# A hybrid decoder layer with 32 experts: expert rows scattered by token, routing by rank, and a reordered start and end

## The chip, the cores and the metric

The kernel runs on one core of one Trainium2 chip. The metric is the device time of one execution in microseconds. The core has five engines that run their own instruction streams and meet only at semaphores: TensorE (PE, matrix products), VectorE (DVE), ScalarE (ACT), GpSimd (POOL) and SyncE (SP). DMAs are issued from SP, ACT and POOL.

## What is computed

One decoder layer over 1024 tokens of width 1024, all float32:

```python
h = rms_norm(x, norm1_gain) * (1 + sc1) + sh1        # six modulation vectors from silu(c) @ w_ada
proj = h @ w_in                                      # 1024 x 2576
x = x + g1 * (concat(sgu_mixer(...), gla_mixer(...)) @ w_out)
h2 = rms_norm(x, norm2_gain) * (1 + sc2) + sh2
# router: best of 4 groups, best 2 of its 8 experts, gates by softmax
x = x + g2 * sum over the 2 chosen experts e of gate_e * ((silu(h2 @ w1[e]) * (h2 @ w3[e])) @ w2[e])
out = rms_norm(x, final_gain)
```

There are 32 experts with w1, w3 (1024 x 512) and w2 (512 x 1024). Each token goes to two of them, so there are 2048 pairs of token and expert.

## The kernel before

Products run in float32r by splitting each operand into a high and a low part: ACT makes the high part, DVE the low part (`low`, L1542), and PE adds three products (high x high, high x low, low x high).

**Stages.** (1) Start: DVE forms the modulation vectors from `w_ada` (`ada`, L1344), ACT takes the squares of the token tiles for the norm (`x_norm`, `x_norms_left`, L1019 to L1028), PE transposes the tiles, and the columns for q and k are made (`qk_columns`, L701). (2) The mixer. (3) The output projection, after which each tile of x and of the normed x goes to DRAM. (4) Routing on DVE (L1645 to L1736), with three products on PE. (5) A loop over expert blocks. (6) The combination of the two expert rows of each token, the final norm, and the output.

**Blocks.** A block is up to 128 tokens of one expert. Each of the 32 experts has one base block, and an expert with more than 128 tokens has extra blocks. With this data there are 3 extra blocks, so 35 blocks, numbered 0 to 34. `block_tokens` (`idx`) holds the token numbers of a block in one column; places without a token hold a number past the last token, and the gather skips them.

**The loop, by engine.** For block b, the engines run these steps, each in the written order:

- PE (`block_step`, L957): `up(b)` 48 products, `row_transposes(b+1)` of the gathered rows, `down(b-1)` 24 products, `hidden_transposes(b)`.
- ACT (L1236): silu(b), the transposed rows of b+1 modulated and made high, the high parts of w3 of b+1, of the hidden values of b, of w2 of b, `store(b-1)` (a DMA of 128 rows to `y_dram`, by block), the high part of w1 of b+2.
- DVE (L1762): `hidden(b)`, the low parts of w1, of the rows and of w3 of b+1, `hidden_low(b)`, `gated_rows(b-1)` (L1749: the result of `down(b-1)` times the gate rows g2, into `expert_out`, and then `dn_ev` counts up), the low part of w2 of b.
- POOL (`gather`, L613): for block b, wait until the transposes of block b-2 have read the buffer, copy a column of token numbers (L618), a second small operation that reads that copy (L620), and an indirect DMA that gathers the rows (L621). `token_rows` has two buffers.
- SP (`weights`, L521): weight halves of 1 MB, each when the low part of the same half has been made.

After the last block POOL gathers two rows per token from `y_dram` by slot number in 16 indirect DMAs (L648). ACT scales the first, DVE adds the second and x, ACT takes the squares, DVE normalizes, ACT stores.

```python
            with pool.Fori(1, NE // 2) as q:
                gather(2 * q, q, 0, False)
                gather(2 * q + 1, q, 1, False)
```

Of the kernel before, what the change touches and what calls it, by code (L numbers as in the profile page):

```python
# [30 lines left out]
P = 128  # L31
# [18 lines left out]
ABSENT = 2 * SEQ  # L50
# [3 lines left out]
def trunk(nc, x, c, w_ada, b_ada, norm1_gain, norm2_gain, w_in, a_v_gain, a_w_s, a_b_s, b_w_alpha,  # L54
# [4 lines left out]
    y_dram = nc.dram_tensor("expert_out_scratch", (NBLK * P, D), F32, kind="Internal").ap()  # L59

    ctx = ExitStack()
    with ctx:
# [55 lines left out]
        ioe = sb("ioe", [P, NE], I32)  # L118
        base1 = sb("base1", [P, NE])
# [3 lines left out]
        tokf = sb("token_id", [P, NT])  # L123
        gt1 = sb("gate_first", [P, NT])
        gt2 = sb("gate_second", [P, NT])
        sli = sb("slot_i", [P, 2, NT], I32)
        place_i = sb("place_i", [P, 2, NT], I32)
# [3 lines left out]
        iota_blk = sb("iota_blk", [P, NBLK])  # L131
        idx = sb("block_tokens", [P, NBLK], I32)
        idc = [sb("block_col0", [P, 1], I32), sb("block_col1", [P, 1], I32)]
# [58 lines left out]
        iota_i = prepared[:, 13 * D:13 * D + P + NBLK].bitcast(I32)  # L192
# [6 lines left out]
        xT = sb("rows_T", [P, KT, P])  # L199
        yb_last = xT[:, :, :].rearrange("p k t -> p (k t)")  # L200
# [8 lines left out]

        fx = big[:, 0:NT * D].rearrange("p (i n) -> p i n", i=NT)  # L210
        fy1 = [big[:, (NT + 2 * i) * D:(NT + 2 * i + 1) * D] for i in range(NT)]
# [30 lines left out]
        full1 = route(NT, NG, EPG)  # L242
        full2 = route(NT, NG, EPG)
        both = route(NT, NE)
        rank = route(NT, NE)
        rank2 = route(NT, NE)
        prev = route(NT, NE)
# [5 lines left out]
        cmpj = route(MAXEXTRA, NE)  # L253
        sl = route(2, NT)
# [3 lines left out]
        place = route(2, NT)  # L258
        first_slot = route(2, NT)
# [3 lines left out]
        block_token = route(2 * NT, NBLK)  # L263

        def bank(name):
# [3 lines left out]
                                              ("PJ0", "PJ1", "T0", "T1", "SC0", "SC1", "SC2", "OB")]  # L269
        T4 = [T0[:, :].rearrange("p (k t) -> p k t", k=4), T1[:, :].rearrange("p (k t) -> p k t", k=4)]  # L270
# [17 lines left out]
                    rows_flat[:, 0:EW].rearrange("p (k n) -> p k n", k=KT),  # L288
                    rows_flat[:, EW:2 * EW].rearrange("p (k n) -> p k n", k=KT)]
# [102 lines left out]
        idc_made = sem("idc_made")  # L392
        xg_in = [sem("xg_in0"), sem("xg_in1")]
# [9 lines left out]
        y_zero = sem("y_zero")  # L403
# [3 lines left out]
        y1_scaled = sem("y1_scaled")  # L407
# [35 lines left out]
        def _(sp):  # L443
# [28 lines left out]
            with nc.allow_non_contiguous_dma(reason="small constants"):  # L472
                sp.dma_start(w_a[:, :, :], win_v[:, :, C_A:P_IN]).then_inc(wa_in, 16)
                sp.dma_start(bal[:, :], b_b_alpha[0, :].rearrange("(c p) -> p c", p=P)).then_inc(const_in, 16)
                sp.dma_start(bsT[:, :], a_b_s[0, :, :].rearrange("h t -> t h")).then_inc(const_in, 16)
            sp.dma_start(wal[:, :], b_w_alpha[0, :, :]).then_inc(const_in, 16)
            sp.dma_start(ws_raw[:, :, :], a_w_s[0, :, :, :].rearrange("h t s -> t h s")).then_inc(const_in, 16)
            sp.dma_start(vgb, a_v_gain[0, :].partition_broadcast(P)).then_inc(const_in, 16)
            sp.dma_start(ogb, b_out_gain[0, :].partition_broadcast(P)).then_inc(const_in, 16)
            sp.wait_ge(ada_sum, N_EARLY)  # L480
            sp.dma_start(rows[:, 2:NT, :], x[0, 2 * P:NT * P, :].rearrange("(i p) n -> p i n", p=P)).then_inc(xa_in[2], 16)
# [39 lines left out]
            def weights(n, b, e, first=False):  # L521
                k = KT if n < 2 else FKT
                src = (w1, w3, w2)[n][0, e, :, :].rearrange("(p k) n -> p k n", k=k)
# [35 lines left out]
            weights(2, n_extra + NE - 1, e_last)  # L559

            sp.wait_ge(x1_out, 16 * NT)
            for n in range(3):
                sp.wait_ge(lo_made[n], 2 * n_extra + 2 * NE)
            sp.dma_start(fx, x1_dram.rearrange("(i p) n -> p i n", p=P)).then_inc(fx_in, 16)
            sp.wait_ge(out_out, 16 * NT)


        @block.gpsimd
# [1290 lines left out]
```

## Time and profile before

| | us |
|---|---|
| median of 3 runs | 1287.72 (1285.27 to 1288.31) |
| the profiled execution's own time | 1282.34 |
| its span, first to last instruction | 1280.6 |
| start of PE's transposes of block 2 | 623.55 |
| start of PE's transposes of block 34 | 1192.09 |
| PE busy over the span | 1113.2 (87%) |
| DVE / ACT / POOL busy | 950.6 / 843.2 / 202.1 |

In the rows further below, each line of a timeline has the start, the duration, the engine, the line of the kernel, the operation with its output and inputs, and how many such instructions were merged; in brackets stands how long the engine was idle before it and who released it. L12 is line 12 of the kernel before.

### The profile page before, as it was taken

How to read it: one execution, taken by the hardware profiler on the slowest of the kernel's cores; microseconds unless marked ns; L12 is line 12 of the kernel's file. 1: busy time of each engine (PE TensorE's matmuls, PEld its weight loads, DVE VectorE, ACT ScalarE, POOL GpSimd, SP SyncE). 2: the span in 40 equal slices, each digit the busy share in tenths (PEclk: the TensorE clock that was granted, in tenths of full speed). 3: DMA queues.
4: the chain of work that ended last, by engine and by line, in shares of the span. 5: the costliest groups of instructions: out<-in, count | busy, mean ns of one | idle time of the engine just before them, and what ended most of it. 6: DMA issues, size and time to landing. Idle time of an engine off the chain costs nothing.

```text
span 1280.6 us, 15717 instructions
## 1 busy us (share of the span) xinstructions
PE 1113.2 (87%) x5468; PEld 933.1 (73%) x5468; DVE 950.6 (74%) x1239; ACT 843.2 (66%) x1103; POOL 202.1 (16%) x158
## 2 busy tenths in 40 slices
PE   0599999999898999836999999999999999999920
PEld 0489877778777778725788888888888888888810
DVE  5664366552556475683899999999999999999738
ACT  2522456688931125503999889998898988989626
POOL 1020000000000000001133322333223332230022
PEclk9989999899998899856999999999999999999965
DMA  9672101003173643531899999999999999999667
GB/s 348 210 198 67 67 1 67 1 2 132 66 250 125 216 186 159 207 122 47 313 401 400 417 391 404 398 396 402 396 393 400 394 395 398 386 391 388 248 253 304
DMA packets 77583, 330.92 MB, mean 258 GB/s; under 512 B 13522, under 2 KB 14050, under 8 KB 50660
## 3 DMA queue, kind: packets, MB, share of 16 engines
q1 hardware_dynamic: 59732, 278.41, 56.6%
q0 software_dynamic: 10608, 29.37, 7.0%
q10 hardware_dynamic: 7200, 22.58, 4.3%
q8 instruction: 25, 0.41, 0.1%
q14 instruction: 18, 0.15, 0.0%
HBM read 300.97 MB, written 39.32 MB: 266 GB/s over the span
## 4 chain that ended last, share of the span: by engine, by line
PE 73%; DVE 13%; ACT 7%; DMA 4%; issue 3%; ACTq 0%; POOL 0%; DVEq 0%; POOLq 0%
PE SC L915 15%; PE PJ L729 13%; PE PJ L927 10%; PE PJ L928 10%; PE PJ L932 10%; PE PJ L707 3%; PE T L907 3%; DMA mixer_work<-in_w_ada 2%; DVE mix_gain_rows L1357 1%; DVE ada_sums L1357 1%; PE SC L939 1%; PE SC L698 1%; PE OB L819 1%; PE SC L753 1%; DVE gate_rows L1357 1%
## 5 line engine op out<-in xcount | busy, mean ns | idle before, releaser
L1547 DVE TENSOR_TENSOR expert_weights_low<-expert_weights,expert_weights_high 128x2048 fp32r<-128x2048 f32 x210 | 470.9, 2283 | 10.4 <-ACT expert_weights_high L1207 10.4
L1207 ACT ACTIVATE expert_weights_high<-expert_weights 128x2048 fp32r<-128x2048 f32 x210 | 389.7, 1906 | 45.6 <-DVE expert_out L1755 33.9
L927 PE MATMUL PJ<-expert_weights_high,rows_T_high 128*128 128x512 f32 x560 | 223.8, 400 | 6.7 <-ACT rows_T_high L1219 6.7
L928 PE MATMUL PJ<-expert_weights_low,rows_T_high 128*128 128x512 f32 x560 | 220.6, 394 | 0.0
L932 PE MATMUL PJ<-expert_weights_high,rows_T_low 128*128 128x512 f32 x560 | 138.6, 390 | 0.0
L927 PEld LDWEIGHTS PJ<-expert_weights_high,rows_T_high 128*128 128x128 f32 x560 | 107.0, 191 | 28.8 <-ACT rows_T_high L1219 7.3
L1215 ACT ACTIVATE rows_T<-T,sh,a 128x128 f32<-128x128 f32 x280 | 101.4, 467 | 38.9 <-PE T L907 38.8
L928 PEld LDWEIGHTS PJ<-expert_weights_low,rows_T_high 128*128 128x128 f32 x560 | 106.7, 191 | 21.6
L932 PEld LDWEIGHTS PJ<-expert_weights_high,rows_T_low 128*128 128x128 f32 x560 | 105.1, 188 | 21.8
L915 PE MATMUL SC<-expert_weights_high,hidden_T_high 128*128 128x512 f32 x280 | 113.4, 405 | 7.0 <-DVE expert_weights_low L1547 7.0
L915 PE MATMUL SC<-expert_weights_high,hidden_T_low 128*128 128x512 f32 x280 | 110.5, 395 | 0.0
L915 PE MATMUL SC<-expert_weights_low,hidden_T_high 128*128 128x512 f32 x280 | 110.3, 394 | 0.0
L621 POOL DMA_INDIRECT token_rows<-xn_scratch,block_col x35 | 94.3, 2693 | 7.3 <-issue 2.4
L618 POOL COPY block_col<-block_tokens 128x1 int32 (+1 forms) x35 | 6.2, 178 | 560.8 <-PE T L907 401.7
L729 PE MATMUL PJ<-even_weights_high,token_cols_high 128*128 128x512 f32 x192 | 81.6, 425 | 3.9 <-DVE even_weights_low L1414 3.9
L729 PE MATMUL PJ<-odd_weights_high,token_cols_high 128*128 128x512 f32 x192 | 79.4, 413 | 0.8 <-ACT mixer_rows L1053 0.8
L729 PE MATMUL PJ<-even_weights_low,token_cols_high 128*128 128x512 f32 x192 | 77.7, 405 | 0.0
L729 PE MATMUL PJ<-even_weights_high,token_cols_low 128*128 128x512 f32 x192 | 77.4, 403 | 0.0
L729 PE MATMUL PJ<-odd_weights_low,token_cols_high 128*128 128x512 f32 x192 | 76.3, 397 | 0.0
L729 PE MATMUL PJ<-odd_weights_high,token_cols_low 128*128 128x512 f32 x192 | 76.1, 397 | 0.0
L620 POOL TENSOR_TENSOR block_col_copy<-block_col 128x1 int32<-128x1 int32 x35 | 68.1, 1947 | 3.0
L915 PEld LDWEIGHTS SC<-expert_weights_high,hidden_T_high 128*128 128x128 f32 x280 | 53.4, 191 | 17.7 <-DVE expert_weights_low L1547 7.6
(299 smaller groups left out, 1894.8 us busy)
## 6 DMA issues: line engine op xcount, KB each, us to landing
expert_weights<-in_w SPq DMA_DIRECT2D x210, 1024.0 KB, 7.5
expert_out_scratch<-expert_out ACTq DMA_DIRECT2D x34, 512.0 KB, 7.9
mixer_work<-in_w_ada SPq DMA_DIRECT2D x8, 2048.0 KB, 8.8
expert_out_scratch<-zeros POOLq DMA_DIRECT2D x4, 2048.0 KB, 15.6
even_weights<-in_w_in SPq DMA_DIRECT2D x6, 1024.0 KB, 7.3
mixer_rows<-in_w_ada SPq DMA_DIRECT2D x2, 2048.0 KB, 18.3
odd_weights<-in_w_in SPq DMA_DIRECT2D x4, 1024.0 KB, 10.7
mixer_rows<-in_x POOLq DMA_DIRECT2D x8, 512.0 KB, 4.2
```

What stands on the lines that cost most here:

```text
L620: g.tensor_tensor(idp[:, :], idc[par][:, :], idc[par][:, :], ALU.add)
L621: pool.indirect_dma_start(out=xr[par], out_offset=None, in_=xn2_dram, in_offset=bass.IndirectOffsetOnAxis(ap=idc[par][:, 0:1], axis=0), bo ...
L707: last = mm(QK[m // 2][:, m % 2, :], lhs, rhs, start=(k == 0 and j == 0), stop=(k == KT - 1 and j == 2))
L729: last = mm(acc[:, :], lhs[:, k, :], rhs, start=(k == 0 and j == 0), stop=(k == KT - 1 and j == 2))
L907: last = tp(T4[k // 4][:, k % 4, :], cols[:, k, :], ident[:, :])
L915: last = mm(acc[:, :], lhs[:, k, :], rhs[:, k, cols], start=(k == 0 and m == 0), stop=(k == k_tiles - 1 and m == 2))
L927: mm(acc[:, :], x_hi[:, k, :], hi[:, k, :], start=(k == 0), stop=False)
L928: mm(acc[:, :], x_hi[:, k, :], lo[:, k, :], start=False, stop=False)
L932: last = mm(acc[:, :], x_lo[:, k, :], hi[:, k, :], start=False, stop=(k == KT - 1))
L1207: f(w_hi[:, n, half], raw[:, n, half], ACT.Copy).then_inc(hi_made[n], 1)
L1215: last = f(xT[:, k, :], T4[k // 4][:, k % 4, :], ACT.Identity, scale=a2[:, k:k + 1], bias=sh2[:, k:k + 1])
L1547: tt(w_lo[:, n, half], raw[:, n, half], w_hi[:, n, half].bitcast(F32), ALU.subtract).then_inc(lo_made[n], 1)
```

## The change

The diff has some 1000 lines. These are its parts.

**Rows scattered by token.** `y_dram` holds 2048 rows, two per token (row 2t for the first expert of token t, 2t+1 for the second), and no longer one row per place of a block. A second table `row` holds for each place of a block the row it goes to. ACT's `store` is gone; POOL scatters instead, in the same stream as its gathers:

```diff
+            def scatter(b, r, par, first=False, rows_of=None, done=None):
+                col = rwc[par if done is None else 2 + par]
+                if r is not None and not first:
+                    pool.wait_ge(y_out[par], 16 * r)
+                g.tensor_copy(col[:, :], row[:, bass.ds(b, 1)]).then_inc(rwc_made, 1)
+                pool.wait_ge(rwc_made, b + 1)
+                pool.wait_ge(dn_ev, b + 1)
+                g.tensor_tensor(idp[:, :], col[:, :], col[:, :], ALU.add)
+                pool.indirect_dma_start(out=y_dram, out_offset=bass.IndirectOffsetOnAxis(ap=col[:, 0:1], axis=0),
+                                        in_=yb[par] if rows_of is None else rows_of, in_offset=None,
+                                        bounds_check=2 * SEQ - 1, oob_is_err=False
+                                        ).then_inc(y_out[par] if done is None else done, 16)
...
-            gather(0, 0, 0, True)
-            gather(1, 0, 1, True)
-            with pool.Fori(1, NE // 2) as q:
-                gather(2 * q, q, 0, False)
-                gather(2 * q + 1, q, 1, False)
+            gather(0, 0, 0, idx[:, 0:1])
+            gather(1, 0, 1, idx[:, 1:2])
+            gather(2, 1, 0)
+            scatter(0, 0, 0, first=True)
+            gather(3, 1, 1)
+            scatter(1, 0, 1, first=True)
+            with pool.Fori(2, NE // 2) as q:
+                gather(2 * q, q, 0)
+                scatter(2 * q - 2, q - 1, 0)
+                gather(2 * q + 1, q, 1)
+                scatter(2 * q - 1, q - 1, 1)
...
-                                gather(2 * q + par + NE, q + NE // 2, par, False)
+                                gather(2 * q + par + NE, q + NE // 2, par)
+                                scatter(2 * q + par + NE - 2, q + NE // 2 - 1, par)
```

The four DMAs of 2 MB that cleared part of `y_dram` during the start are gone.

**Routing.** The 24 and 8 small one-hot products become five with 4-D operands. The prefix over tiles is one scan, its sum over the 128 tokens is added by a second product into the same bank, and the base blocks' table is indexed by the rank within the expert alone (16 products of 32 columns). What concerns the extra blocks (counts, places, their own 16 products into another bank) and the gate values moves behind it, among the steps of block 0:

```diff
-            for i in range(NT):
-                for oh, dst in ((oh1, full1), (oh2, full2), (t8, both.rearrange("p i (g e) -> p i g e", g=NG))):
-                    last = tt(dst[:, i, :, :], ...)
+            tt(both.rearrange("p (g e) i -> p i g e", g=NG), by_group(ohg), by_expert(t8), ALU.mult).then_inc(both_made, 1)
+            dve.wait_ge(both_made, 1)
+            v.tensor_tensor_scan(prevf[:, 1:n], bothf[:, 0:n - 1], resetf[:, 1:n], 0.0, ALU.add, ALU.mult).then_inc(both_made, 1)
...
+            for m in range(2 * NT):
+                ts(place_hot[:, m, :], iota_slot[:, :], rank[:, m:m + 1], None, ALU.is_equal).then_inc(slots_made, 1)
...
+            low(0, 0, (1,))
+            low(1, 0)
...
+            extra_counts()
+            modulate_first_rows()
+            extra_blocks()
             rows_low(0)
+            extra_places()
+            gates()
             low(0, 1)
```

The low parts of the first weights stand behind the last token tile's transposes and behind the table. The rows of block 0 are modulated half by ACT and half by DVE, and the rows of block 1 are transposed ahead of `up(0)`.

**Start.** ACT's first exponential waits for `c` alone; two of the early pieces of `w_ada` land elsewhere, so that the tiles 2 to 7 of x are loaded without waiting for four pieces of the modulation; ACT takes their squares in two portions between its other steps; DVE makes half of one low part after the first modulated tile; PE does two column products before it transposes tile 2.

```diff
             hT_high(0)
+            for i in (2, 3, 4):
+                squares(i)
             take_alow(0)
             hT_high(1)
             take_alow(1)
+            for i in (5, 6, 7):
+                squares(i)
             x_norms_left()
```

**End.** The last block's w2 goes into the buffer of w1, so its load and split don't wait for the block before. After the last scatter SP loads both rows of each token tile in one plain DMA of 1 MB. PE adds x (by the identity) and the first row (by a diagonal of gates) in PSUM, DVE adds the second in two instructions per tile.

```diff
-            weights(2, n_extra + NE - 1, e_last)
+            weights(0, n_extra + NE, e_last, matrix=2)
...
+            sp.wait_ge(experts_left, 3)
+            sp.wait_ge(y_last_out, 32)
+            token_rows = y_dram.rearrange("(t j) n -> t (j n)", j=2)
+            for i in range(NT):
+                sp.dma_start(fy[i], token_rows[i * P:(i + 1) * P, :]).then_inc(y_in[i], 16)
...
-                link(stt(fy1[i], fy2[i], gt2[:, i:i + 1], fy1[i], ALU.mult, ALU.add))
-                tt(fy1[i], fy1[i], fx[:, i, :], ALU.add).then_inc(x2_made, 1)
+                for hf in range(2):
+                    cols = slice(hf * HALF, (hf + 1) * HALF)
+                    last = stt(fy1[i][:, cols], fy2[i][:, cols], gt2[:, i:i + 1], SUMS[i % 4][hf][:, :], ALU.mult, ALU.add)
+                last.then_inc(x2_made, 1)
```

## Rows read from the trace of the kernel before

**Rows 1.** The page, chain that ended last: share of the span by engine.
```profile
PE 73%; DVE 13%; ACT 7%; DMA 4%; issue 3%; ACTq 0%; POOL 0%; DVEq 0%; POOLq 0%
```
**Rows 2.** Stretches: length, busy (count) of PE, PEld, DVE, ACT, POOL, granted clock, DMA, GB/s.
```profile
550.30:580.80 30.50, 9.14 (x36) 8.08 (x36) 28.34 (x131) 0.44 (x2) 0.02 (x1) 0.50 0.17 63
...
861.30:879.05 17.75, 17.75 (x87) 14.88 (x86) 16.81 (x12) 15.96 (x18) 5.28 (x4) 1.00 0.99 396
1192.10:1237.60 45.50, 32.44 (x137) 26.11 (x135) 25.25 (x20) 17.72 (x22) 0.00 (x0) 0.87 0.59 229
1237.60:1280.60 43.00, 0.00 (x0) 0.00 (x0) 30.57 (x32) 21.68 (x33) 16.22 (x16) 0.50 0.78 293
```
**Rows 3.** Timeline, one period of the loop, from the transposes of block 16.
```profile
872.29 1.05 PE L907 MATMUL T<-ident,token_rows 128*128 128x128 f32 x8
...
873.59 0.18 POOL L618 COPY block_col<-block_tokens 128x1 int32 x1 [12.24 <-PE T L907]
...
873.72 4.48 DVE L1547 TENSOR_TENSOR expert_weights_low<-expert_weights,expert_weights_high 128x2048 fp32r<-128x2048 f32 x2
873.85 2.21 POOL L620 TENSOR_TENSOR block_col_copy<-block_col 128x1 int32<-128x1 int32 x1
...
876.20 2.92 POOL L621 DMA_INDIRECT token_rows<-xn_scratch,block_col  x1
...
884.86 0.68 DVE L1755 TENSOR_TENSOR expert_out<-SC,gate_rows 128x512 f32<-128x512 f32 x1
...
885.46 4.48 DVE L1547 TENSOR_TENSOR expert_weights_low<-expert_weights,expert_weights_high 128x2048 fp32r<-128x2048 f32 x2
...
890.05 1.05 PE L907 MATMUL T<-ident,token_rows 128*128 128x128 f32 x8
```
**Rows 4.** The lines L620 and L621: duration ns min/median/max; DMA landing after its issue.
```profile
L620 POOL TENSOR_TENSOR block_col_copy<-block_col x35: 185/2206/2283, 581.0 to 1158.1; 128x1 int32<-128x1 int32 x35
L621 POOL DMA_INDIRECT token_rows<-xn_scratch,block_col x35: 1032/2915/2918, 581.8 to 1158.8; - x35
DMA to landing us min/median/max: 3.3/10.3/11.6
```
**Rows 5.** Timeline of POOL, the first and the fourth gather.
```profile
581.83 1.09 POOL L621 DMA_INDIRECT token_rows<-xn_scratch,block_col  x1 [0.59 <-issue]
...
608.24 1.03 POOL L621 DMA_INDIRECT token_rows<-xn_scratch,block_col  x1 [0.78 <-issue]
```
**Rows 6.** DMA issues of 608 to 622 us: KB each, us to landing.
```profile
token_rows<-xn_scratch,block_col POOLq DMA_INDIRECT x1, 6.3
```
**Rows 7.** Timeline of PE: transposes of blocks 0, 2 and 34.
```profile
586.39 1.94 PE L907 MATMUL T<-ident,token_rows 128*128 128x128 f32 x8 [7.18 <-DMA token_rows<-xn_scratch,block_col]
...
623.55 1.05 PE L907 MATMUL T<-ident,token_rows 128*128 128x128 f32 x8
...
1192.09 1.05 PE L907 MATMUL T<-ident,token_rows 128*128 128x128 f32 x8
```
**Rows 8.** Timeline of the start.
```profile
12.31 0.21 ACT L1017 ACTIVATE c_exp<-c_cols 128x8 f32<-128x8 f32 x1 [5.06 <-DMA b_ada_cols<-in_b_ada]
...
55.01 1.04 ACT L1027 ACTIVATE unused_squares<-mixer_rows 128x1024 bf16<-128x1024 f32 x1
...
65.20 6.32 DVE L1392 TENSOR_SCALAR mixer_rows<-mixer_rows,rs 128x1024 f32<-128x1024 f32 x6 [10.11 <-ACT rs L1004]
```
**Rows 9.** The chain in order of time, around tile 2: start, us, what.
```profile
76.31 5.75 PE PJ L707 x48
```
**Rows 10.** The page, DMA issues: KB each, median us to landing.
```profile
early_ada_weights<-in_w_ada SPq DMA_DIRECT2D x1, 2048.0 KB, 9.5
```
**Rows 11.** Timeline of routing.
```profile
543.53 2.63 DVE L1534 TENSOR_SCALAR mixer_work<-T,a,sh 128x128 f32<-128x128 f32 x8
...
556.37 2.54 DVE L1675 TENSOR_TENSOR route_tiles<-route_tiles 128x32 f32<-128x32 f32 x24
...
572.14 7.06 PE L896 MATMUL SC<-route_tiles 128*128 128x48 f32 x32 [11.10 <-DVE route_tiles L1722]
```

More of the change, by code:

```diff
@@ L49 @@
 BIG = 1e30
-ABSENT = 2 * SEQ
+ABSENT = 4 * SEQ
 (A_QI, A_KD, A_L64, A_L32, A_QD, A_KG) = range(6)
@@ L402, in trunk @@
         dn_ev = sem("dn_ev")
-        y_zero = sem("y_zero")
+        y_in = [sem("y_in%d" % i) for i in range(NT)]
         y_out = [sem("y_out0"), sem("y_out1")]
@@ L940, in hidden_transposes, with down @@
                 last.then_inc(hidT_mm, 1)
-            def down(b, first=False):
+            def down(b, first=False, slot=2):
                 pe.wait_ge(hidT_ev, b + 1)
-                pe.wait_ge(lo_made[2], 2 * b + 2)
+                pe.wait_ge(lo_made[slot], 2 * b + 2 if slot else 2 * b + 4)
                 if not first:
@@ L1007, in _ @@
             act.dma_start(cT[:, :], c.rearrange("a (p k) -> (a p) k", k=KT)).then_inc(norms_in, 16)
+            act.wait_ge(norms_in, 16)
+            act.wait_ge(consts_made, 1)
+            f(cE[:, :], cT[:, :], ACT.Exp, scale=-1.0).then_inc(act_done, 1)
+            chain.n += 1
             act.dma_start(gain1[:, :], norm1_gain.rearrange("a (p k) -> (a p) k", k=KT)).then_inc(norms_in, 16)
@@ L1013, in _ @@
                                  ).then_inc(norms_in, 16)
-            act.wait_ge(norms_in, 16 * 7)
-            act.wait_ge(consts_made, 1)
-            f(cE[:, :], cT[:, :], ACT.Exp, scale=-1.0).then_inc(act_done, 1)
-            chain.n += 1
             def x_norm(i):
@@ L1213, in rows_high @@
                     act.wait_ge(x_lo_made, b)
-                for k in range(KT):
+                for k in range(k_tiles):
                     last = f(xT[:, k, :], T4[k // 4][:, k % 4, :], ACT.Identity, scale=a2[:, k:k + 1],
@@ L1242, in block_step @@
                 high(2, b, first)
-                if not first:
-                    store(b - 1, 1 - par)
                 if nxt2:
@@ new lines, in _ @@
+            ranks = SC0[:, 0:n].rearrange("p (e i) -> p i e", e=NE)
+            for j in range(2):
+                last = tt(chosen[:, j * NT:(j + 1) * NT, :], full[:, j * NT:(j + 1) * NT, :], ranks, ALU.mult)
+            link(last)
+            link(v.tensor_reduce(rank, chosen, AX.X, ALU.add))
+            for j in range(2):
+                dve.wait_ge(xn2_out[j], 16 * NT // 2)
+            for m in range(2 * NT):
+                ts(place_hot[:, m, :], iota_slot[:, :], rank[:, m:m + 1], None, ALU.is_equal).then_inc(slots_made, 1)
@@ L1739, in rows_low, with modulate_first_rows @@
+            def modulate_first_rows():
+                dve.wait_ge(xg_mm, 1)
+                for k in range(KT // 2, KT):
+                    last = ts(xT[:, k, :], T4[k // 4][:, k % 4, :], a2[:, k:k + 1], sh2[:, k:k + 1], ALU.mult, ALU.add)
+                last.then_inc(rows_split, 1)
             def rows_low(b):
```

432 lines of the change are left out of this document (229 added, 203 removed).

## The prediction

> **What bounds the kernel now.** I read the chain that ended last first: 73% of the span is PE [rows 1]. The windows by stage say where: in a period of the loop, 17.75 us, PE is busy for all of it, DVE for 16.81 and ACT for 15.96, POOL for only 5.28 [rows 2]. From the transposes of block 2 to those of block 34 PE takes 1192.09 - 623.55 = 568.54 us [rows 7], 32 periods of 17.77 us. So 44% of the time is a loop in which PE never waits, and what touches the loop is multiplied by 32. Start, routing and end are chains with PE mostly idle or at half clock; there a gain is a gain once.
>
> **The loop.** The views to read are the timeline of one period and the two POOL lines. Call T(n) the start of PE's transposes of block n. At T(16) = 872.29 PE has read one of the two buffers, POOL goes on at 873.59 and gathers block 18, which PE needs only at the next-but-one transposes; POOL had waited 12.24 us for that moment [rows 3]. A gather has over a period of slack now, and that is the cover which its cost has: copy 0.18, small operation 2.2, issue 2.9, landing 10.3 us after the issue began (medians) [rows 3, 4].
>
> The change puts `scatter(n-2)` in POOL's stream between `gather(n)` and `gather(n+1)`, and the scatter waits for `dn_ev`, that is for `gated_rows(n-2)` on DVE. DVE does those last but one in its step, after the low parts of w3 and of the hidden values. With n = 16: the gated rows of block 14 end at 884.86 + 0.68 = 885.54, 13.25 us after T(16) and 4.5 us before T(17) at 890.05 [rows 3]; behind them come `scatter(14)` and then `gather(17)`, whose rows T(17) needs. PE is in order as well: `down(15)`, and with it the next gated rows, stand behind T(17). A ring is closed that was open before: transposes, gated rows, scatter, gather, transposes. Its length takes the place of the 17.77 us wherever it is longer.
>
> Its terms, from one T to the next:
> - T to the end of the gated rows: 13.25 us warm [rows 3]. With PE idle before each T it will be at half clock: after an idle of 7.18 us the transposes of block 0 took 1.94 us instead of 1.05 [rows 7]. That puts 0.9 us on it: 14.2.
> - The scatter: its small operation and its issue. DVE starts the low part of w2 right behind the gated rows (4.48 us, two instructions) [rows 3], and beside such work POOL's small operation took 2.2 and the issue 2.9; without it 0.19 and 1.03 [rows 3 to 5]. The low part is always there at this moment, so 2.2 + 2.9 + 0.2 for gaps = 5.3.
> - The gather: copy 0.18, small operation 0.19, gaps of 0.1 and 0.6 [rows 3 to 5]: 1.1. By then DVE is through with w2 (4.4 us after the gated rows) and waits for the silu of the next block, so I take the prices without DVE.
> - Landing: 3.3 at least, 10.3 in the full loop, and 6.3 for the fourth gather, which ran with weights loading part of the time and DVE idle [rows 4 to 6]. The slower loop is like the last: 6.3.
>
> Sum 14.2 + 5.3 + 1.1 + 6.3 = 26.9 us, against 17.77: 9.1 us per period. PE's own work from T to the end of the next `up` is 17.8 us, some 20 with the cold part, so PE idles 6 to 7 us ahead of each T, which fits the half clock assumed. All other steps (w1 of the next block on ACT and DVE, silu, hidden) end before 26.9. Intervals concerned: T(2) to T(34), since already `gather(3)` stands behind `scatter(0)`: 32 x 9.1 = +291 us.
>
> Ends of this cost. Cheapest: warm T, nothing held by DVE, the shortest landing: 13.25 + (0.1 + 0.19 + 0.6 + 1.03) + (0.28 + 0.19 + 0.6) + 3.3 = 19.5, +1.8 per period, +56 us. Dearest: the gather held too and landing as in the full loop: 14.2 + 5.3 + (0.28 + 2.2 + 0.15) + 10.3 = 32.4, +14.7, +469 us. I take the middle, since DVE's low part beside the scatter is certain and beside the gather is not.
>
> That POOL is held by DVE is the rows' statement (2.2 against 0.19 and 2.9 against 1.03 [rows 4, 5]). The Trainium skill, SBUF — State Buffer, section "Who interferes with whom", says that a VectorE tensor_tensor with two SBUF inputs holds up GpSimd's reads, but infers that it leaves descriptor generation alone. The first half fits the rows; by the second the scatter's issue would take 1.03 and the time would come out 32 x 1.9 = 61 us lower. The trace has 2.9 beside exactly such instructions, so I go by it.
>
> ACT's store and its wait go away; PE bounds the loop and not ACT, so this is worth nothing. Fewer bytes are written (only real rows), also nothing, since DMA is not what PE waits for.
>
> **Start.** ACT's first exponential sat 5.06 us waiting for the last small load, and DVE's modulation sums, which run without a gap, hang on it [rows 8]. The first piece of w_ada, issued at 0.8, lands 9.5 later [rows 10], so about 4.7 us are gained there. Next, DVE idles 10.11 us until 65.20 for the norms of tiles 2 to 7, while ACT takes six squares, 1.04 each and 0.2 for reading the sum [rows 8]; they now lie in ACT's waits for PE, of which about 3 us are free, so the norms come 2.9 further forward. Two of the four column products, 5.75 a pair [rows 9], run before tile 2's transposes instead of behind them; half of that shows, as DVE's scaling of the six tiles (6.32 [rows 8]) is late next. Together -10; between -4 (x lands late) and -13.
>
> **Routing.** The low part ahead of the last modulated tile goes behind it; DVE came to that tile only at 543.53 [rows 11], and by the 4.5 us of such a pair [rows 3], half of which now comes before the last logits, routing starts 2.5 us earlier. The window from there to `block_tokens` is 30.5 us with DVE busy for 28.3 [rows 2]. In it 24 small products of 2.54 us [rows 11] become one of about 0.45, eight of the same kind one, and the counts, prefix sums and slots become two products, a reduction and the wait for PE: I count 10 us to the first `place_hot`, where DVE had 21. The table stays at 7 us: 16 products at half clock, 7.06 [rows 11], with DVE ahead of PE. With two instructions behind, 10.2 + 7.3 + 0.6 = 18.1 against 30.5, -12. The first gather's copy is gone (-0.5), and in block 0 the moved extras fill DVE's gaps and block 1's transposes come sooner, with 16 more products on PE: -2. In all -17, between -10 and -20.
>
> **End.** Before, 45.5 us from T(34) to the last rows in DRAM and 43.0 from there to the end [rows 2]. The last w2 no longer waits for the low part of the one before: from T(34) 20.3 to the end of `up`, 5.5 for `down(33)`, 2.2 for the hidden values, 1.3 gated rows, 5.5 `down(34)`, 1.3 gated rows, 1.9 scatter, 3.3 landing [rows 4, 5], 41. Then 8.4 MB of rows and 4.2 MB of output at about 396 GB/s [rows 2] are 32 us, partly beside the 10 us of arithmetic and store behind the last tile: 37 instead of 43. Together -10, between -15 and 0 (if PE's float32 products run at half clock).
>
> **Sum.** 1282.3 (the profiled execution) + 291 - 10 - 17 - 10 = 1537. That execution stands 5.4 us under the median of the runs, so 1542 on the scale of the median.
>
> **Rivals.**
> 1. The loop is closed but cheap: POOL runs between DVE's instructions, rows land in under 5 us. Speaks for it: the shortest landing of 3.3; against it: the median of 2.9 for the issue shows that the long price is the rule. A period of 19.5 to 24, 1307 to 1450; 15%.
> 2. The gather pays the loop's full prices, since the weight loads are queued just then and the low part of w1 of the next block comes beside it. A period above 31, 1675 to 1720; 8%.
> 3. The other side: the gather is not on the path. If the rows of a block land within 4.5 us of the gated rows' end, PE keeps its 17.77 and only the gains count: 1287.7 - 37 = 1251. It decides at 4.5 us; scatter and gather at their very cheapest take 6.3. So this needs the gated rows earlier by 1.8 us or more in each period, which nothing in DVE's order gives. 6%, and 1% for landing within 0.3% of before.
>
> My forecast, a period of 24 to 31 us, has 70%. The range: 24 us is 1288 - 37 + 199 = 1450, 31 us is 1288 - 37 + 423 = 1674; I give 1440 to 1670. A change of 0.3% (4 us) is what a measurement can tell from none. Faster 6%, same 1%, slower 93%.
>
> **What would show it.** PE's transposes of block 3 and later should wait 5 to 9 us each for the DMA `token_rows<-xn_scratch`, POOL's column copy for the gather should no longer wait for PE, and POOL's scatter should wait for DVE's `expert_out`; distance of T's near 27 us; granted clock in the loop clearly under 1.00; DMA share well under 0.99. Start of routing some 12 us earlier, `block_tokens` about 18 us behind the last logits. It is wrong if the distance of T's is 17.8, or if PE waits for something else there.

## The result, and the profile after

The changed kernel takes 1573.56 us (median of 4 runs, 1569.28 to 1581.72) beside 1286.9 us for the kernel before: 1.2238 times as long, 95% interval 1.221 to 1.2267. The forecast was 1542, range 1440 to 1670. The profiled execution has a span of 1572.5 us and its own time is 1574.23 us.

The page of the changed kernel: the chain that ended last by engine and by line, and three groups (line, engine, operation, tiles, count, then busy time and mean ns, then idle time before and its releaser).

```profile
PE 30%; DMA 19%; DVE 16%; ACT 14%; issue 12%; POOL 8%; POOLq 1%; SPq 0%; DVEq 0%; ACTq 0%
...
L946 PE MATMUL T<-ident,token_rows 128*128 128x128 f32 x280 | 68.0, 421 | 264.0 <-DMA token_rows<-xn_scratch,block_col 250.7
...
L640 POOL TENSOR_TENSOR block_col_copy<-row_col 128x1 int32<-128x1 int32 x35 | 69.6, 1988 | 671.6 <-DVE expert_out L1849 656.5
```

The gather's line, from its issue to its landing:

```profile
DMA to landing us min/median/max: 3.4/6.9/11.3
```

PE had 73% of the chain [rows 1]; now a DMA, DVE, ACT, POOL and bare issue time share it, which is the look of a ring through several engines. PE sits 264.0 us ahead of its transposes, 250.7 of them for the gather, and POOL's scatter waits for DVE's `expert_out`. The gather lands 6.9 us after its issue in the median, where it was 10.3 [rows 4].

One period of the loop, from the timeline (start, us, engine, line, what, idle before):

```profile
891.26 1.97 PE L946 MATMUL T<-ident,token_rows 128*128 128x128 f32 x8 [10.79 <-DMA token_rows<-xn_scratch,block_col]
...
904.72 0.68 DVE L1849 TENSOR_TENSOR expert_out<-SC,gate_rows 128x512 f32<-128x512 f32 x1
905.32 4.49 DVE L1611 TENSOR_TENSOR expert_weights_low<-expert_weights,expert_weights_high 128x2048 fp32r<-128x2048 f32 x2
905.56 2.10 POOL L640 TENSOR_TENSOR block_col_copy<-row_col 128x1 int32<-128x1 int32 x1 [21.49 <-DVE expert_out L1849]
907.81 2.90 POOL L641 DMA_INDIRECT expert_out_scratch<-expert_out,row_col  x1 [0.15 <-issue]
910.71 0.19 POOL L623 COPY block_col<-block_tokens 128x1 int32 x1
910.99 0.19 POOL L625 TENSOR_TENSOR block_col_copy<-block_col 128x1 int32<-128x1 int32 x1
911.68 1.04 POOL L627 DMA_INDIRECT token_rows<-xn_scratch,block_col  x1 [0.51 <-issue]
...
918.63 1.97 PE L946 MATMUL T<-ident,token_rows 128*128 128x128 f32 x8 [7.54 <-DMA token_rows<-xn_scratch,block_col]
```

And nearly the same stretch as a window (length, busy time and count of PE, PEld, DVE, ACT, POOL, then granted clock, DMA share, GB/s):

```profile
893.00:920.00 27.00, 19.46 (x85) 15.97 (x84) 17.01 (x11) 15.98 (x17) 8.38 (x6) 0.88 0.61 208
```

It reads as a ring: transposes at 891.26, gated rows done at 905.40, scatter done at 910.71, gather's DMA instruction begun at 911.68, rows there for the transposes at 918.63. Against [rows 3] the gather's column copy no longer waits for PE. In the window PE is busy for 19.46 of 27 us, clock 0.88, DMA share 0.61, where all three were full [rows 2].

T(2) is now at 603.75 and T(34) at 1494.25: 890.5 us against 568.54, or 32 periods of 27.83 us (26.1 to 30.9). Over this stretch the granted clock is 0.86 and the DMA share 0.69. Before the loop 19.8 us are gained (T(2) was at 623.55), behind it 10.2 (78.25 us from T(34) to the end against 88.5). 322.0 - 19.8 - 10.2 = 292 us, the difference of the two spans (1572.5 - 1280.6).

### The profile page after: what moved, and what is told of

It reads as the page before. It is cut to its first block, busy times and chain, and to the rows that moved or that the text cites. A ratio compares the mean times of both kernels' runs of the same rounds, so it can differ in the third digit from the quotient of the medians.

```text
span 1572.5 us, 15889 instructions
## 1 busy us (share of the span) xinstructions
PE 1218.6 (77%) x5566; PEld 999.6 (64%) x5566; DVE 944.1 (60%) x1197; ACT 836.0 (53%) x1100; POOL 278.5 (18%) x237
## 4 chain that ended last, share of the span: by engine, by line
PE 30%; DMA 19%; DVE 16%; ACT 14%; issue 12%; POOL 8%; POOLq 1%; SPq 0%; DVEq 0%; ACTq 0%
DMA token_rows<-xn_scratch,block_col 15%; PE PJ L751 11%; POOL expert_out_scratch L641 6%; ACT rows_T L1288 6%; DVE expert_weights_low L1611 5%; PE T L946 4%; ACT expert_weights_high L1280 4%; PE PJ L729 1%; DVE hidden_T_low L1853 1%; PE SC L954 1%; DVE expert_out L1849 1%; DVE expert_out L1848 1%; DMA mixer_work<-in_w_ada 1%; POOL block_col_copy L640 1%; PE OB L841 1%
## 5 line engine op out<-in xcount | busy, mean ns | idle before, releaser
L1611 DVE TENSOR_TENSOR expert_weights_low<-expert_weights,expert_weights_high 128x2048 fp32r<-128x2048 f32 x210 | 471.3, 2287 | 19.8 <-ACT expert_weights_high L1280 19.8
L946 PE MATMUL T<-ident,token_rows 128*128 128x128 f32 x280 | 68.0, 421 | 264.0 <-DMA token_rows<-xn_scratch,block_col 250.7
L946 PEld LDWEIGHTS T<-ident,token_rows 128*128 128x128 f32 x280 | 54.4, 219 | 278.1 <-DMA token_rows<-xn_scratch,block_col 264.2
L1835 DVE TENSOR_TENSOR rows_T_low<-rows_T,rows_T_high 128x1024 fp32r<-128x1024 f32 x35 | 42.9, 1225 | 259.1 <-ACT rows_T_high L1304 259.1
L640 POOL TENSOR_TENSOR block_col_copy<-row_col 128x1 int32<-128x1 int32 x35 | 69.6, 1988 | 671.6 <-DVE expert_out L1849 656.5
L954 PE MATMUL SC<-expert_weights_high,hidden_T_high 128*128 128x512 f32 x280 | 133.4, 477 | 2.7 <-DVE token_rows L1907 2.7
L954 PE MATMUL SC<-expert_weights_low,hidden_T_high 128*128 128x512 f32 x280 | 125.7, 449 | 0.0
L954 PE MATMUL SC<-expert_weights_high,hidden_T_low 128*128 128x512 f32 x280 | 123.5, 441 | 0.0
L641 POOL DMA_INDIRECT expert_out_scratch<-expert_out,row_col x33 | 95.5, 2893 | 5.1 <-issue 5.1
```

The lines of the kernel that those rows point to most:

```text
L640: g.tensor_tensor(idp[:, :], col[:, :], col[:, :], ALU.add)
L641: pool.indirect_dma_start(out=y_dram, out_offset=bass.IndirectOffsetOnAxis(ap=col[:, 0:1], axis=0), in_=yb[par] if rows_of is None else ro ...
L946: last = tp(T4[k // 4][:, k % 4, :], cols[:, k, :], ident[:, :])
L954: last = mm(acc[:, :], lhs[:, k, :], rhs[:, k, cols], start=(k == 0 and m == 0), stop=(k == k_tiles - 1 and m == 2))
L1611: tt(w_lo[:, n, half], raw[:, n, half], w_hi[:, n, half].bitcast(F32), ALU.subtract).then_inc(lo_made[n], 1)
L1835: tt(x_lo[:, :, :], xT[:, :, :], x_hi[:, :, :].bitcast(F32), ALU.subtract).then_inc(x_lo_made, 1)
```

## Experiments

Eight kernels were run. The four terms of the ring, each a mean over the 31 periods from T(3) to T(34) read from the timelines of PE, DVE and POOL, are the common measure:

| us | T to gated rows done | scatter | gather issued | landing, to next T | period |
|---|---|---|---|---|---|
| changed kernel | 14.13 | 5.30 | 2.03 | 6.27 | 27.73 |
| e2, only the wait, in the kernel before | 14.13 | none | 5.64 | 7.43 | 27.20 |
| e3, low part of w2 later | 17.32 | 1.91 | 2.04 | 3.75 | 25.02 |
| e4, gated rows earlier | 9.86 | 5.30 | 5.36 | 7.17 | 27.68 |
| e5, half the weight bytes | 14.11 | 5.30 | 2.02 | 3.81 | 25.24 |
| e6, e4 and column ahead | 10.16 | 5.31 | 3.12 | 7.98 | 26.57 |

T is the start of PE's transposes, as in the prediction. Here a column starts where the one before ends, so "gather issued" reaches to the end of the DMA instruction and "landing" starts there.

### The ring opened: the scatter one block later

```diff
-            scatter(0, 0, 0, first=True)
             gather(3, 1, 1)
+            scatter(0, 0, 0, first=True)
+            gather(4, 2, 0)
             scatter(1, 0, 1, first=True)
-            with pool.Fori(2, NE // 2) as q:
+            gather(5, 2, 1)
+            scatter(2, 1, 0)
+            with pool.Fori(3, NE // 2) as q:
                 gather(2 * q, q, 0)
-                scatter(2 * q - 2, q - 1, 0)
+                scatter(2 * q - 3, q - 2, 1)
                 gather(2 * q + 1, q, 1)
-                scatter(2 * q - 1, q - 1, 1)
+                scatter(2 * q - 2, q - 1, 0)
...
```

The same scatters, waits and operations, with every scatter behind one more gather, in the extra blocks too.

> The changed kernel, with each scatter one place later in POOL's stream (gather(n), scatter(n-3) instead of scatter(n-2)); nothing else differs. Theory (the ring transposes, gated rows, scatter, gather, transposes sets the period of 27.9 us): the gather no longer stands behind gated rows that end 4.5 us before it is needed, it has a period more; the period falls back to PE's 17.77 us, so 1573.6 - 32 x 10.1 = 1251 us (1245 to 1260). Rival A (POOL's scatter work or the scattered writes themselves slow the loop): the time stays over 1500. Rival B (part of it): ACT, DVE or the DMA become late in a loop with scatters, a period of 18.5 to 20, 1275 to 1320.

Measured: 1247.9 us (1247.38 to 1249.52), ratio to before 0.9706 (0.9658 to 0.9754). The window of the loop:

```profile
610.00:1160.00 550.00, 550.00 (x2604) 461.34 (x2603) 521.03 (x342) 495.08 (x528) 298.00 (x186) 1.00 0.99 381
```

One period of POOL in the timeline:

```profile
970.24 2.10 POOL L640 TENSOR_TENSOR block_col_copy<-row_col 128x1 int32<-128x1 int32 x1 [7.45 <-DVE expert_out L1858]
972.49 2.90 POOL L641 DMA_INDIRECT expert_out_scratch<-expert_out,row_col  x1 [0.15 <-issue]
975.40 0.20 POOL L623 COPY block_col<-block_tokens 128x1 int32 x1
...
976.37 2.86 POOL L627 DMA_INDIRECT token_rows<-xn_scratch,block_col  x1 [0.51 <-issue]
```

PE is busy for all of it again, all distances of T's are 17.76 us. POOL still waits 7.45 us for the gated rows and pays the full prices, but each gather now has a period of slack. The whole loss is thus the order of two steps on POOL, and everything else in the change together gains 37.5 us by the medians (1285.38 for the kernel before, measured beside it, less 1247.9).

### The ring alone, in the kernel before

```diff
-            def gather(b, r, par, first):
+            def gather(b, r, par, first, ring=True):
                 if not first:
+                    if ring:
+                        pool.wait_ge(dn_ev, b - 2)
...
-            with pool.Fori(1, NE // 2) as q:
+            gather(2, 1, 0, False, ring=False)
+            gather(3, 1, 1, False)
+            with pool.Fori(2, NE // 2) as q:
                 gather(2 * q, q, 0, False)
```

> The kernel before, with one thing added: from block 3 on, POOL's gather(n) also waits until the gated rows of block n-3 are made. No scatter, no other part of the change. Theory (ring): 14.1 to the end of the gated rows, 0.4 copy, 2.2 small operation held by the low part of w2, 8.8 to 10.3 from the issue (held as well) to the landing: a period of 25.7 to 27.2, 32 times 7.9 to 9.4, so 1540 to 1590 us. Rival (it is the scatter's own work on POOL and in the DMA queues that costs the time, not the order): 1287, no change.

Measured: 1587.82 us (1584.04 to 1593.37), ratio 1.236 (1.2295 to 1.2425). This kernel has no scatter on POOL; only the wait for the gated rows was added to its gathers. The chain by engine:

```profile
PE 27%; DMA 20%; DVE 20%; ACT 15%; issue 12%; POOL 5%; POOLq 0%; ACTq 0%; DVEq 0%
```

POOL and PE in one period of the timeline:

```profile
879.45 1.83 POOL L620 COPY block_col<-block_tokens 128x1 int32 x1 [21.30 <-DVE expert_out L1759]
881.36 2.12 POOL L622 TENSOR_TENSOR block_col_copy<-block_col 128x1 int32<-128x1 int32 x1
883.63 1.04 POOL L623 DMA_INDIRECT token_rows<-xn_scratch,block_col  x1
893.14 1.97 PE L911 MATMUL T<-ident,token_rows 128*128 128x128 f32 x8 [8.66 <-DMA token_rows<-xn_scratch,block_col]
```

The period is 27.17 us over all 32 intervals. The wait alone makes the loss; the scatter's own 5.3 us are not added to it, since without the scatter the gather's two small operations come to lie beside DVE's low part of w2 instead (1.83 and 2.12 us in place of 0.19 each).

### The low part of w2 behind the next `hidden`

```diff
             def block_step(b, r, par, first=False, nxt=True, fresh=False):
                 hidden(b, first)
+                if not first:
+                    low(2, b - 1)
                 if nxt:
...
                     gated_rows(b - 1, r - 1 + par, 1 - par, fresh)
-                low(2, b)
```

> The changed kernel, with DVE's low part of w2 of block b moved behind hidden(b+1), so that DVE is idle while POOL scatters and gathers. Theory (ring, and POOL held by DVE's low part): the scatter costs 0.1+0.2+0.6+1.0 = 1.9 instead of 5.3, so the period is 24.4 with the landing unchanged, 1573.6 - 32 x 3.4 = 1463; the loads of w2 and w1 then also come later than the gather, and with a landing of 4.5 instead of 7.4 it would be 21.5 and 1370. So 1370 to 1470. Rival (the ring holds, but POOL's 5.3 us are its own and not DVE's hold): over 1530.

Measured: 1484.96 us (1482.99 to 1487.99), ratio 1.155 (1.1491 to 1.161): 89 us less than the changed kernel, 15 us above the end of the expected range. POOL and PE in one period:

```profile
967.70 0.69 DVE L1849 TENSOR_TENSOR expert_out<-SC,gate_rows 128x512 f32<-128x512 f32 x1
968.54 0.19 POOL L640 TENSOR_TENSOR block_col_copy<-row_col 128x1 int32<-128x1 int32 x1 [20.91 <-DVE expert_out L1849]
969.28 1.03 POOL L641 DMA_INDIRECT expert_out_scratch<-expert_out,row_col  x1 [0.56 <-issue]
...
971.29 1.04 POOL L627 DMA_INDIRECT token_rows<-xn_scratch,block_col  x1 [0.50 <-issue]
976.58 1.16 PE L946 MATMUL T<-ident,token_rows 128*128 128x128 f32 x8 [1.26 <-DMA token_rows<-xn_scratch,block_col]
...
981.14 0.79 PE L954 MATMUL SC<-expert_weights_high,hidden_T_high 128*128 128x512 f32 x1 [3.40 <-DVE expert_weights_low L1611]
```

With DVE idle the scatter costs 1.91 instead of 5.30: that POOL is held by DVE is shown. The landing fell by 2.5 too. But PE's `down` now waits 3.40 us for the low part of w2, and the gated rows come 3.2 us later. That is what the expectation left out: the saving on one term was in part lost on another.

### The gated rows ahead of w3's low part

```diff
                     rows_low(b + 1)
+                    if not first:
+                        gated_rows(b - 1, r - 1 + par, 1 - par, fresh)
                     low(1, b + 1)
                 hidden_low(b)
...
-                else:
-                    gated_rows(b - 1, r - 1 + par, 1 - par, fresh)
                 low(2, b)
```

> The changed kernel, with DVE's gated rows of block b-1 ahead of the low part of w3 of b+1 instead of behind it and the hidden values. Theory (ring): the gated rows then end about 10.3 us after the transposes (down(b-1) ends at 9.0 with part of it at half clock) instead of 14.1; the scatter is held by the low part of w3 as it was by that of w2, so 3.8 us less per period, 1573.6 - 32 x 3.8 = 1452 (1430 to 1480). Rival (the term before the scatter isn't in the ring): 1574.

Measured: 1566.18 us (1562.52 to 1567.49), ratio 1.2181 (1.2121 to 1.2241). The theory's 1452 missed by 114 us. The time lies near the rival's 1574, but not for its reason: the term ahead of the scatter did fall. The timeline says what happened:

```profile
968.62 4.48 DVE L1611 TENSOR_TENSOR expert_weights_low<-expert_weights,expert_weights_high 128x2048 fp32r<-128x2048 f32 x2
968.86 2.10 POOL L640 TENSOR_TENSOR block_col_copy<-row_col 128x1 int32<-128x1 int32 x1 [16.92 <-DVE expert_out L1849]
971.11 2.88 POOL L641 DMA_INDIRECT expert_out_scratch<-expert_out,row_col  x1 [0.15 <-issue]
973.62 4.48 DVE L1611 TENSOR_TENSOR expert_weights_low<-expert_weights,expert_weights_high 128x2048 fp32r<-128x2048 f32 x2
974.00 1.95 POOL L623 COPY block_col<-block_tokens 128x1 int32 x1
976.03 2.13 POOL L625 TENSOR_TENSOR block_col_copy<-block_col 128x1 int32<-128x1 int32 x1
978.30 1.05 POOL L627 DMA_INDIRECT token_rows<-xn_scratch,block_col  x1
```

The gated rows did come 4.3 us sooner. But DVE now has two pairs of low products behind them instead of one, with little between, so the gather is held as well: +3.3, and +0.9 on the landing. In the changed kernel the gather was cheap only because the scatter had outlasted DVE's pair.

The rows show when POOL gets through. A pair of 4.48 us is two instructions of 2.24. POOL's first small operation ends at 970.96, DVE's first half at 970.86; the copy ends at 975.95 and the sum at 978.16, the halves of the second pair at 975.86 and 978.10. Each POOL operation ended 0.06 to 0.10 us after a DVE instruction did.

### The weight loads with half of their bytes

```diff
                     ks = slice(h * k // 2, (h + 1) * k // 2)
+                    if not first:
+                        ks = slice(h * k // 2, h * k // 2 + k // 4)
                     sp.dma_start(dst[:, ks, :], src[:, ks, :]).then_inc(raw_in[n][h], 16)
```

> The changed kernel, but from block 1 on every weight load of the loop carries half of its bytes (the other half of each tile keeps what it held, so the products are of stale weights); all waits and instructions stay. Theory: the ring is as predicted and its fourth term, the landing of the gather (6.9 us median, 7.4 by what is left of the 27.86 us period), is long because the gather shares the DMA engines with the weight loads. With half of their bytes it falls towards the 3.4 us that the shortest landing took, some 3 us for each of 32 periods: 1574 - 96 = 1478 us (1450 to 1510), period 24.8. Rival: the landing is the gather's own (128 rows of 4 KB through a software queue) and the loads do not matter: 1560 to 1574. Second rival: the loads are themselves on the path, so that every period loses more than the landing does: under 1440.

Measured: 1484.15 us (1481.52 to 1488.28), ratio 1.153 (1.1493 to 1.1568). The products are of stale weights here, so only the times count. The time is as expected, and the table shows where it comes from: three terms stay within 0.02 us, the landing alone goes from 6.27 to 3.81. The DMA issues on this kernel's page, weight loads and gather (KB each, median us to landing):

```profile
expert_weights<-in_w SPq DMA_DIRECT2D x204, 512.0 KB, 4.6
...
token_rows<-xn_scratch,block_col POOLq DMA_INDIRECT x33, 4.8
```

4.8 us from issue to landing in place of 6.9. So the half of the weight bytes that was left out had cost 2.5 us of each period's landing, 79 us of the loop. What the other half still costs was not measured.

### The gated rows earlier, and the gather's column made ahead

```diff
+            def gather_column(b, r, par):
+                pool.wait_ge(xg_mm, b - 1)
+                pool.wait_ge(xg_in[par], 16 * r)
+                g.tensor_copy(idc[par][:, :], idx[:, bass.ds(b, 1)]).then_inc(idc_made, 1)
+                pool.wait_ge(idc_made, b - 1)
+                g.tensor_tensor(idq[:, :], idc[par][:, :], idc[par][:, :], ALU.add)
...
                 pool.wait_ge(rwc_made, b + 1)
+                if column_of is not None:
+                    gather_column(*column_of)
                 pool.wait_ge(dn_ev, b + 1)
```

> The kernel with the gated rows ahead of low(1) (1566 us), and the gather's two small operations (copy of the column, sum with itself) moved ahead of the scatter's wait for the gated rows. In its trace before this edit the gated rows end 9.3 us after the transposes instead of 14.1, but the gather is issued 10.6 us later instead of 7.3, because its two small operations now lie beside VectorE's products and take 1.95 and 2.13 us instead of 0.19. Theory: a GpSimd instruction that touches SBUF gets in only when the running VectorE tensor_tensor ends, and the part of an indirect DMA behind that (0.97 us) runs beside the next one. Then the gather's DMA instruction, now 4.3 us earlier, lies inside VectorE's pair and takes up to 2.9 us itself: net 2.5 us for each of 32 periods, 1566 - 80 = 1486 us (1465 to 1510), period 24.8. Rival: the whole DMA instruction is held for as long as VectorE runs: it cannot end before the pair does (978.1), and the gain is under 0.3 us a period: 1555 to 1566. Second rival: what is won is lost in the landing, since an earlier gather meets more weight loads: 1530 to 1555.

(`idq` is a second scratch column, so that the two sums write different places.)

Measured: 1530.8 us (1524.41 to 1534.16), ratio 1.1888 (1.1842 to 1.1933), above the theory's range (to 1510) and at the lower edge of its second rival's (1530 to 1555). DVE and POOL:

```profile
965.50 4.48 DVE L1623 TENSOR_TENSOR expert_weights_low<-expert_weights,expert_weights_high 128x2048 fp32r<-128x2048 f32 x2
...
966.19 2.49 POOL L632 DMA_INDIRECT token_rows<-xn_scratch,block_col  x1 [0.31 <-issue]
```

The gather's DMA instruction ends at 968.68: 0.94 us behind the end of DVE's first half (967.74) and 1.3 us before the pair is through (969.98). So it is held until the running DVE instruction ends, and its last 0.9 us, nearly all of what it takes alone (1.0), run beside the next one; the first rival, that the whole instruction is held for as long as DVE runs, falls. The term "gather issued" fell by 2.24 us as the theory said (2.5). Of that, 0.8 went to the landing and 0.3 to the gated rows, so 1.1 per period is left. The theory's step that failed is that the landing would stay as it was. Why the landing grows when the gather comes earlier is not settled: that it meets more of the weight loads fits e5, but no run here separates the two.

### The first gathers with no weight load beside them

Edit to the kernel with the scatter one block later (which e8 has too):

```diff
+            sp.wait_ge(lo_made[0], 1)
+            sp.wait_ge(xg_in[0], 16)
+            sp.wait_ge(xg_in[1], 16)
             weights(0, 1, 1)
             weights(1, 1, 1)
```

> The kernel with the scatter one block later (1248 us), and the weight loads of block 1 held until the first two gathers have landed. Theory: the first gather took 10.7 us to land instead of 4.4 only because three 1 MB weight loads were released with it; alone it takes 3.4 to 4.5, block 0's transposes come 6 us earlier, and 5 of them reach the end: 1243 us (1240 to 1245), ratio to the kernel with the scatter later 0.996. Rival: the held loads of block 1 are late in their turn (1.5 MB behind each other at 7 to 8 us each) and take it all back: 1246 to 1252.

Measured: 1241.51 us (1239.69 to 1244.66, 5 runs), ratio to before 0.9647 (0.9621 to 0.9673). PE's transposes of block 0 in the timeline:

```profile
564.32 1.94 PE L958 MATMUL T<-ident,token_rows 128*128 128x128 f32 x8 [6.97 <-DMA token_rows<-xn_scratch,block_tokens]
```

The first two gathers among the DMA issues of 555 to 575 us:

```profile
token_rows<-xn_scratch,block_tokens POOLq DMA_INDIRECT x2, 5.6
```

The same two gathers took 9.2 in the kernel without the edit and 10.7 in the changed kernel. The time is in the expected range, but the theory's 6 us for block 0 did not come: T(0) is at 564.32 instead of 565.98, 1.7 us earlier. T(1) and T(2) are 3.1 us earlier (T(2) 598.50 against 601.63), and the span is 3.1 us shorter. The medians of the two kernels stand 6 us apart, but they were taken on different chips, and the intervals of their ratios to the kernel before overlap. The median is 3.5% below the kernel before, the lowest of the study.

### The router product of tile 6 ahead of tile 7's transposes

```diff
-            norm_transposes(NT - 1)
             logits(NT - 2)
+            norm_transposes(NT - 1)
             logits(NT - 1)
```

> As the one before, and TensorE does the router product of tile 6 ahead of the transposes of tile 7. Theory: the routing does not start earlier than it does because VectorE's write of tile 7 into the one buffer waits for that product (idle 5.40 us before 535.40, the product 3.46 us long behind the transposes); ahead of them it lies in TensorE's idle time of 3.58 us, so the write starts 3 us earlier: 1240 us (1237 to 1243). Rival: the product only pushes the transposes of tile 7 back by its own length and nothing is won: as the one before within 1 us.

Measured: 1243.22 us (1241.99 to 1246.99, 5 runs), ratio 0.9673 (0.9645 to 0.97): no gain to be told, as the rival said, though not by its mechanism. Routing did start 4.1 us earlier (its first reduction at 538.56 against 542.66 in e7), so it is shown that DVE's write waited for this product. But 2.4 of these 4.1 us are lost again in the table product, which takes 7.03 us where e7 has 4.60:

```profile
548.64 7.03 PE L938 MATMUL SC<-route_tiles 128*128 128x32 f32 x32 [1.18 <-DVE route_tiles L1772]
```

The window of 525 to 558 us:

```profile
525.00:558.00 33.00, 18.92 (x78) 17.17 (x78) 21.91 (x69) 8.66 (x8) 1.03 (x1) 0.50 0.22 81
```

The granted clock of that window is 0.50, the lower level throughout; in e7 it is 0.60. That the edit caused the lower level is not shown: the same product, with the router products in their old order, took either time. In the changed kernel and in e3, which have the same code up to this point:

```profile
550.85 7.04 PE L926 MATMUL SC<-route_tiles 128*128 128x32 f32 x32 [1.18 <-DVE route_tiles L1760]
...
550.97 4.60 PE L926 MATMUL SC<-route_tiles 128*128 128x32 f32 x32 [1.18 <-DVE route_tiles L1760]
```

In e8 the first gather is issued 1.7 us earlier in all. The two profiled spans differ by 2.6 us (1240.2 and 1242.8), but the profiled execution is the shortest run of e8 (1241.99) and the longest of e7 (1244.66), and in the medians nothing is left of the gain.

## Why the prediction came out as it did

**The ring: right in place and kind.** Forecast 14.2 + 5.3 + 1.1 + 6.3 = 26.9 us; measured on the same cuts 14.13, 5.30, 0.98 (to the start of the gather's DMA instruction) and 7.32 from there to the next T, 27.73. e1 shows that without the ring the period is 17.76, e2 that the ring alone gives 27.17. The half clock assumed for the transposes (1.97 us) is in the rows.

**The mis-sized term: the landing.** It was put at 6.3 from the fourth gather, before the loop was full [rows 6], and came to 7.3 in the mean. The other three terms together are 0.2 us under their forecast, so the landing is the whole of the miss: 32 us, against the 31 by which the loop was missed (322 for 291). e5 shows that the weight loads are part of it: with half of their bytes 2.5 us of it go. That the gather of [rows 6] had fewer loads beside it than one in the loop is the likely reason for the 1.0 us, and was not measured.

**That POOL is held by DVE: right in the sum, and finer than it was told.** The scatter cost 5.30 as forecast, and 1.91 with DVE idle (e3). The prediction weighed the inference of the Trainium skill, SBUF — State Buffer, "Who interferes with whom", that descriptor generation is left alone by a tensor_tensor, at 61 us less. The time did not come out so: the scatter's DMA instruction took 2.90. But in e6 the last 0.9 us of such an instruction ran beside the next tensor_tensor. The rows don't tell which part of the instruction is the generation; they fit the inference of the Trainium skill if the held part is a read that comes ahead of it, such as that of the column of row numbers, which is not shown.

**Start: right.** -10 forecast; tile 7's transposes came at 528.67 instead of 538.12, -9.5. Its terms come close too: DVE's modulation sums begin 4.8 us earlier (10.19 instead of 15.01, forecast 4.7) and its scaling of the six tiles 6.8 (58.37 instead of 65.20, forecast 7.6).

**Routing: one step failed, one was not seen.** The window to `block_tokens` went from 30.3 to 17.6 us (forecast 18.1, right). The failed step is "routing starts 2.5 us earlier" because the low part goes behind the last modulated tile. DVE's write of tile 7 stood at 543.53 [rows 11] not only for the low part but also for PE's product of tile 6, which reads the same buffer; with the low part gone the product is what it waits for. In the kernel before the two ended within 0.3 us of each other, at 543.60 and 543.36:

```profile
539.11 4.49 DVE L1547 TENSOR_TENSOR expert_weights_low<-expert_weights,expert_weights_high 128x2048 fp32r<-128x2048 f32 x2 [1.04 <-ACT expert_weights_high L1207]
...
539.89 3.47 PE L819 MATMUL OB<-w_route,mixer_work 128*128 128x36 f32 x16
```

In the changed kernel:

```profile
528.67 1.97 PE L831 MATMUL T<-ident,mixer_work 128*128 128x128 f32 x8 [3.58 <-DVE mixer_work L1589]
530.43 3.47 PE L841 MATMUL OB<-w_route,mixer_work 128*128 128x36 f32 x16
534.01 2.64 DVE L1598 TENSOR_SCALAR mixer_work<-T,a,sh 128x128 f32<-128x128 f32 x8 [5.40 <-PE OB L841]
```

DVE now idles for the 5.40 us that the low part used to fill. e8 shows that the product was the wait: with it moved, the write came 4.1 us earlier. The step not seen at all is what the moved low parts trigger: they free weight buffers, three loads of 1 MB start, and the first gather comes to lie among them. From the DMA issues of the changed kernel between 555 and 575 us:

```profile
expert_weights<-in_w SPq DMA_DIRECT2D x3, 1024.0 KB, 8.4
token_rows<-xn_scratch,block_tokens POOLq DMA_INDIRECT x2, 10.7
```

From `block_tokens` to T(0) it took 11.1 us instead of 5.7, 5.4 lost. Four other kernels with the same three loads there (e1, e3, e4, e6) took 8.5 to 8.9, e5 with half of their bytes 7.6, and e7 with the loads held back 6.5. So the loads cost about 2.3 us; some 0.8 stay lost in e7, where the two gather instructions still take 2.29 and 1.82 us beside DVE's low parts (the first took 1.09 in the kernel before [rows 5]); and the further 2.2 us are in the changed kernel's own execution alone, their cause open. T(0) to T(2) gained 2.8 (forecast 2). So T(2) came 19.8 us earlier, not 27.

**End: right.** Forecast 41 + 37 us behind T(34); measured 41.1 to the last scattered rows, 78.25 in all, -10.2.

**The rivals.** The cheap ring (under 24) and the dear one (over 31) both lay outside the measured 26.1 to 30.9. The third, 1251 with the gather off the path, is what e1 made true by other means, at 1247.9. That the gains there sum to 37.5 us, as forecast (37), is partly luck: by the two profiled executions they are 34.7 (1280.6 less 1245.9), 21.9 before T(2) where 27 were forecast and 12.6 behind T(34) where 10 were, and the table product took 4.45 us in this execution against 7.04 in the changed kernel's.

The errors: landing +31, start of the loop +7, together 1537 + 38 = 1575, beside the 1574.2 us of the profiled execution.

## What to carry to other kernels

Before a step is put into an in-order queue, ask what it waits for, and whether what stands behind it feeds the thing waited for: a scatter one place too early closed a ring through PE, DVE, POOL and a DMA, and cost 326 us against the same scatter one place later. The length of a ring is the sum of its latencies, busy or not, and a cure that shortens one term must be checked against the others: in e3 part of the gain went into PE's wait, in e4 nearly all of it into the held gather and its landing. A landing time is to be read from a gather under the load that it will meet, and work that is moved can release other transfers just when that one starts.

## What the hardware showed that was not expected

- A POOL operation on one column of 128 integers takes about 0.19 us alone. Beside DVE's tensor_tensor of two SBUF inputs (2.24 us each) it takes 1.3 to 2.3 us as a rule, and ends only just (0.03 to 0.12 us, over all runs) after a DVE instruction ends. It need not be the next one: single operations took 4.30 us (e1), 4.37 (e2) and, in e3, 8.70, through all four of DVE's instructions in a row. Why these were not let in earlier is open.

```profile
1419.13 8.89 DVE L1611 TENSOR_TENSOR expert_weights_low<-expert_weights,expert_weights_high 128x2048 fp32r<-128x2048 f32 x4
...
1419.37 8.70 POOL L640 TENSOR_TENSOR block_col_copy<-row_col 128x1 int32<-128x1 int32 x1 [20.90 <-DVE expert_out L1849]
```

- An indirect DMA instruction beside such DVE work took up to 3.04 us and ended 0.8 to 1.0 us after the end of one of its instructions; alone it took 0.94 to 1.10.
- The same gather of 128 rows took 3.4 to 11.3 us to land within one execution. Halving the bytes of the weight loads took its median from 6.9 to 4.8.
- A product in the routing, with TensorE mostly idle before it, may find either level of the clock from one execution to the next: the table product, 32 instructions, took 7.03 to 7.04 us in three executions (the changed kernel, e5, e8; granted clock over it 0.50, the lower level) and 4.43 to 4.71 in five (e1, e3, e4, e6, e7; 0.78 to 0.83, between the levels). Up to it all but e8 run the same steps. A change in this stage worth 2.4 us can't be told from a single trace of each kernel.
